# Two of four value products of each token tile, moved from slots 15 and 16 to slots 30 and 31

## The edit

In the windows of 32 slots, the third and fourth value product of the tile go to slots 30 and 31; in these slots they stand after the scores and before the transposes, as every item does. Slots 15 and 16 keep only scores, transposes and `mix` on TensorE. The last tile's value products now come after its U products, so GpSimd, which loads the output weights over the memory of the input weights, also waits for the last V product.

```diff
@@ m0_slots, plan(tau, U)
             for c in range(4):
                 put((3 + c) * s if s == 1 else 6 + 2 * c, ("K", tau, c))
-                put((7 + c) * s if s == 1 else 13 + c, ("V", tau, c))
+                put((7 + c) * s if s == 1 else (13, 14, 30, 31)[c], ("V", tau, c))
                 put((11 + c) * s if s == 1 else 17 + c, ("Q", tau, c))
@@ phaseM0, gpsimd
             e.wait_ge(*s_mm.at(info["U", 8, 3][1]))
+            e.wait_ge(*s_mm.at(info["V", 8, 3][1]))
             load_wout(K, e, 0)
```

## The computation

```python
h = modulate(rmsnorm(x, norm_mix_w[i]), sh_m, sc_m)     # and hc from ctx
p = h @ w_in                      # u, v of the gMLP; q, k, v of the attention
uv = jax.nn.gelu(p[..., :O_NA_Q])
v = rmsnorm(uv[..., A_WIDTH:], norm_w)
gate = einsum('gpq,bnqgc->bnpgc', sgu_w, v in chunks of 128) + sgu_b
a_out = u * gate
...
# per grid row of 64 queries and head (8 heads of 64): 8 rows of keys + 256 context keys
s = q @ k.T * scale + bias;  s = where(col_mask, s, NEG_INF)
p = softmax(concat([s_nb, s_cx]));  b_out = p @ v
```

## Baseline

| | |
|---|---|
| time, median of 3 runs | 4006.52 us (3990.52 to 4233.17) |
| profiled execution, its own time | 3995.42 us |
| its span (slowest core; all cores 3963.8 to 3993.9) | 3993.9 us |
| TensorE busy | 3593.8 us, 90% of the span |
| VectorE busy | 1723.6 us, 43% |
| ScalarE busy | 1394.7 us, 35% |
| GpSimd busy | 287.4 us, 7% |
| mean granted TensorE clock, core 0 | 0.959 |

### Profiler output for the unedited kernel

One profiled execution on the slowest core, in us unless ns is written; L12 is line 12 of the kernel. 1 busy time (PEld: TensorE's weight loads), 2 busy tenths in 40 slices (PEclk: granted clock), 3 DMA queues, 4 the chain that ended last, 5 costly groups with the idle time before them and its releaser, 6 DMA issues. The chain is left out here.

```text
span 3993.9 us, 65156 instructions; the slowest of 8 cores (3963.8 to 3993.9 us)
## 1 busy us (share of the span) xinstructions
PE 3593.8 (90%) x22322; PEld 1809.5 (45%) x22322; DVE 1723.6 (43%) x2931; ACT 1394.7 (35%) x2551; POOL 287.4 (7%) x440
## 2 busy tenths in 40 slices
PE   5968888888858999999999969996779999999998
PEld 1234555555533444444444444444544444444443
DVE  0024666666643333333333214557843333333332
ACT  0025666565532223222222215654632222222221
POOL 0031000000020000000000012224300000000000
PEclk9979999999978999999999989998889999999999
DMA  9941333332347346443644463226583544355432
GB/s 238 287 124 59 78 69 69 68 69 48 56 96 195 116 117 180 128 128 104 179 137 122 106 158 90 81 87 182 117 230 83 166 128 138 89 152 146 130 105 74
DMA packets 558688, 492.27 MB, mean 123 GB/s; under 512 B 35738, under 2 KB 488730, under 8 KB 556700
## 3 DMA queue, kind: packets, MB, share of 16 engines
q1 hardware_dynamic: 541956, 437.21, 37.5%
q0 software_dynamic: 16416, 50.90, 7.8%
HBM read 461.24 MB, written 100.76 MB: 141 GB/s over the span
## 5 line engine op out<-in xcount | busy, mean ns | idle before, releaser
L82 PE MATMUL pb<-t 128*128 128x512 bf16 (+3 forms) x10472 | 2319.8, 379 | 136.0 <-DMA t<-ada_w 47.8
L82 PEld LDWEIGHTS pb<-t 128*128 128x128 bf16 (+1 forms) x10472 | 1009.9, 98 | 1334.0 <-issue 329.7
L1044 PE MATMUL pb<-t 128*128 128x512 bf16 x2904 | 629.6, 379 | 0.0
L1193 DVE TENSOR_TENSOR t<-t,pb 128x512 bf16<-128x512 f32 (+1 forms) x374 | 249.8, 671 | 788.5 <-PE pb L82 779.9
L1111 ACT ACTIVATE t<-pb 128x512 f32<-128x512 f32 (+1 forms) x374 | 217.4, 585 | 912.9 <-PE pb L82 912.4
L1134 DVE TENSOR_TENSOR t<-pb,t 128x512 f32<-128x512 f32 x264 | 182.7, 692 | 612.9 <-PE pb L1044 444.7
L1044 PEld LDWEIGHTS pb<-t 128*128 128x128 bf16 x2904 | 284.2, 98 | 342.3
L646 ACT ACTIVATE t<-pb,t 128x896 bf16<-128x896 f32 (+2 forms) x272 | 261.9, 963 | 348.9 <-DVE t L745 342.5
L1060 ACT ACTIVATE t<-t 128x1024 bf16<-128x1024 f32 x132 | 138.9, 1053 | 628.3 <-DVE t L1136 628.2
L745 DVE TENSOR_REDUCE t<-pb 128x1 f32<-128x896 f32 (+2 forms) x272 | 281.2, 1034 | 118.1 <-PE pb L532 113.1
L752 DVE COPY t<-pb 128x896 bf16<-128x896 bf16 (+2 forms) x272 | 161.1, 592 | 145.6 <-PE pb L541 105.8
(11 more groups left out here) (166 smaller groups left out, 2495.3 us busy)
## 6 DMA issues: line engine op xcount, KB each, us to landing
t<-WG SPq DMA_DIRECT2D x374, 512.0 KB, 5.7
t<-ada_w SPq DMA_DIRECT2D x24, 2048.0 KB, 12.1
t<-x SPq DMA_DIRECT2D x64, 512.0 KB, 8.3
XS<-t SPq DMA_DIRECT2D x34, 512.0 KB, 9.1
t<-MIX SPq DMA_DIRECT2D x16, 1024.0 KB, 8.4
t<-XS SPq DMA_DIRECT2D x32, 512.0 KB, 9.1
out<-t SPq DMA_DIRECT2D x32, 512.0 KB, 8.5
WG<-ffn_wg POOLq DMA_DIRECT2D x16, 704.0 KB, 6.7
```

Of the source, the lines that this page charges most:

```text
L82: r = pe.matmul(out, lhsT=ls[i], rhs=rs[i], start=(i == 0), stop=(i == n - 1))
L1044: r = e.matmul(od(i), lhsT=aT[:, jj, b * 128:(b + 1) * 128], rhs=(wda[:, jj, :] if jj < 12 else wdb[:, jj - 12, :])[:, h * 512:(h + 1) * 512],
L1193: e.tensor_tensor(out=aT[:, jj, :n], in0=sgs[g % 2][:, :n], in1=bank(K, 2 * (g % 2) + 1)[:, :n], op=ALU.mult).then_inc(*s_at.up())
```

## A guess before measuring

The prediction took TensorE as the limit in slots 13 to 28 and ScalarE at the window's end. Six windows at 2.2 us each gave 13 us off; it forecast 3992 us, between 3974 and 4008.

## Measured

Change in run time: -0.33%.

The changed kernel took 3986.11 us in the median of 20 runs (3973.26 to 4578.53), the kernel before 4004.45 us beside it. The ratio is 0.9967 with a 95% interval of [0.9955, 0.9978]. The medians still hold nine runs of the kernel before and eight of the changed one in which a die's clock was disturbed, and the ratio leaves those out. On a base of 3995.42 us, the profiled execution of before, it is worth 13 us (9 to 18).

What follows compares the result with a forecast made beforehand.

Steps and rivals of the forecast that it cites:

- a sum of 13 us: Six windows with slots 15, 16, 30 and 31 each save 2.2 us: 6 x 2.2 = 13 us.
- the products cost nothing in slots 30 and 31: Slots 30 and 31: two products of 1.73 us fill TensorE's idle gaps of 1.24 and 5.75 us, at no cost.
- the two emptied slots return 3.46 us less one wait of about 1.24 us: Slots 15 and 16: two products leave, 3.46 us, less one maximum-and-exponential wait of about 1.24 us; 2.2 us a window left.
- One step: Slots 15 and 16: the first bare slot meets the wait, about 1.24 us; slot 17's product covers the second.
- a gain by the clock: Behind the gap: a shorter gap may spare part of the half-speed stretch, at most a microsecond a window, none counted.
- the danger that the window's end would be delayed in full: Slots 30 and 31: products delay the window's end by 3.46 us; 1.3 us more a window, 8 us in all, 4014 us.
- GpSimd's later start of the weight load: GpSimd's weight load: its later start has slack and costs nothing.

## Review

### Why the prediction was right

The main cause of the measured 0.9967 [0.9955, 0.9978] is this: in each of six windows two of the tile's four value products left slots where TensorE sets the pace (15 and 16) and went into a gap that ScalarE sets with its gelu and two table loads (slots 30 and 31). TensorE idled 1.24 and 5.75 us there; with the products in the gap a window, the time from one tile's gelu to the next, is 101.20 us long instead of 103.40, and 6 x 2.2 = 13 us is the whole of the ratio (0.0033 x 3995 us).

- The forecast was 3992 us with a sum of 13 us, at 2.2 us a window. Measured: 2.20 us a window on core 0 (2.0 to 2.6 on the eight cores), 13 us by the ratio. The forecast time lies 14.5 us under the 4006.52 us it starts from, 1.3 us more than the sum of its own terms. That base was the median of three runs, one of them 4233.17 us, so how near 3992 comes to the measured 3986.11 says little; the ratios, 0.9964 forecast and 0.9967 measured, say more.
- It said that the products cost nothing in slots 30 and 31, although the first overfills the 1.24 us gap by 0.5 us, because slot 31's transposes wait for ScalarE's exponential in any case. Shown: with seven eighths of both products left out in that place, the stretch from the next tile's first K product (slot 6) to the gelu stayed 74.50 us and slot 31's transposes came 6.37 us after the gelu, as before and after the change. The overfill was 0.32 us: slot 30's transposes started 1.06 us ahead of the gelu before (727.60 and 728.66) and 0.74 after (722.75 and 723.49).
- It said that the two emptied slots return 3.46 us less one wait of about 1.24 us. The term was slightly mis-sized: an emptied slot returned 1.61 us, not 1.73, since its transposes followed the scores by 0.50 us (674.82 to 675.32) where a product follows them by 0.39; what holds them was not tried. The wait was 1.13 us. The stretch from the K product in slot 6 to the gelu became 2.05 us shorter, not 2.2. The other 0.15 us of the window (0.22 over all eight cores) came from the stretch between the gelu and the K product.
- One step had the wrong place. It put the wait into the first empty slot and had the second covered by slot 17's product. In the trace the first empty slot's transposes wait for nothing, and the second's wait for the exponential of the first's unit. The sum is the same, since there is one wait either way; that this misplaced wait did not move the total is luck. The meaning isn't the same: a single empty slot has no wait. From a unit's scores over maximum and exponential to its transposes it was 3.31 us where TensorE had to wait, and with a product in one of the two slots the transposes come 3.74 us after the scores anyway. With slots 14 and 16 empty in place of 15 and 16, the wait was gone, a window 99.96 us and the ratio 0.9944 [0.9926, 0.9961].
- It named a gain by the clock, at most 1 us a window, and counted none of it. Shown: with the gap long again, when seven eighths of the two products were left out, the time from the gelu to the K product was 26.93 us against 26.78 in the mean of eight cores. The shortest of 40 such stretches was 26.65 us with the long gap and 26.41 with the short one. So about 0.15 us a window, 1 us of the 13, goes with the shorter gap.
- It named the danger that the window's end would be delayed in full. That did not come in slots 30 and 31; it comes two slots earlier: with both products in slot 28, ahead of the scores whose exponential the gelu follows, the stretch from the K product to the gelu was 77.95 us instead of 74.50, 3.45 us more, and the kernel took 1.0013 [1.0001, 1.0025] of the time before.
- It said that GpSimd's later start of the weight load costs nothing. On core 0 the load of the output weights is issued at 1030.59 us, 3.2 us after the last gelu's start, where it was issued 2.8 us ahead of it. From that gelu to the first transposes of the next stage it was 173.6 us in the mean of the eight cores both before (170.3 to 177.4) and after (170.8 to 176.5): no cost that shows, in a stretch that differs by up to 7 us between cores.

The comparison of two single cores would have misled: core 0's span fell by 25.8 us and core 3's rose by 14.8 between the two profiled executions, while the windows of this stage were 2.0 to 2.6 us shorter on each of the eight cores.

### What to carry to other kernels

When engines walk a common list of slots, look for the slot in which another engine holds everything up by itself (here a gelu between two table loads), and find what triggers it (the scores whose exponential the gelu follows): in this kernel 3.46 us of work moved behind the trigger, into gaps of 7 us, cost nothing, and the same work just ahead of it cost its full length. When slots are emptied elsewhere to feed such a gap, empty slots that aren't neighbours: here one was covered by the products around it, and two in a row exposed 1.13 us of the chain through maximum and exponential. Judge a change of a few us in a stage by a period inside that stage, not by one core's span.

### What the runs showed of the hardware

A shorter gap raised the granted clock of the stretch around it, but that gave little time back. From the gelu to the next tile's first K product, on core 0, the mean granted clock was 0.86 with a gap of 5.75 us (the kernel before), 0.87 with that gap when most of the moved products were left out, and 0.91 with a gap of 3.7 us (the change); the stretch took 27.00, 26.93 and 26.78 us in the mean of eight cores. Part of the half-speed time lies in the gap itself, where it delays next to nothing: in the windows of the gelu at 728.66 us before and at 723.49 us after, the clock in the gap was 0.72 and 0.96, and in the 6 us behind it 0.73 and 0.75.

The gap's length alone does not settle the clock: with only the fourth product moved, to slot 31, the gaps were 1.24 and 4.0 us, the mean clock was 0.86 and the stretch 27.31 us, and in one window the clock stood at 0.50 for all of the 6 us behind the gap. Why is open. In all kernels the stretch took between 26.4 and 28.8 us on the eight cores, so that a single window of it can't be used to judge a change of 1 us.

A switch of ScalarE's table between exponential and gelu cost 1.3 us, the load alone: 722.20 us for the load's start and 723.49 for the gelu's, and 727.22 and 728.51 on the way back.
